# GpSimd's share of a gelu put ahead of table loads, and the window keys turned by TensorE instead of VectorE

### Which function is being tuned?

```python
# for each of the 8 batches; q: 4 tokens x 8 heads (2 kv heads x 4), HD = 64
h   = conv(cache_cmp[b], w1) + bias          # [k|v] halves, 255 blocks of 32 tokens, stride 16, hidden 128
out = gelu(h) @ w2                           # kc (key half), vc (value half)
p_c = softmax(q @ kc.T);  o_c = p_c @ vc     # compressed branch
idx = top_k(p_c.sum(heads) @ overlap, 16)    # which 64-token blocks to attend
o_s = softmax(q @ cache_slc[b].k.T, only blocks idx) @ cache_slc[b].v
o_w = softmax(q @ cache_win[b].k.T) @ cache_win[b].v      # the 512 most recent tokens
o   = g0 * o_c + g1 * o_s + g2 * o_w
```

### What does the change do?

1. GpSimd's list of work in one turn of the batch loop. Before: slc_load, four pair sums, four cmp_loads, the cubic of the value half's gelu, four cmp_loads, its product, four pair sums. After: slc_load, four pair sums, cubic, two cmp_loads, product, four cmp_loads, two pair sums, two cmp_loads, two pair sums. The operations are the same ones. The key half's gelu on VectorE is not touched.
2. The window's keys are no longer turned by VectorE. TensorE transposes them (window_turned, four 128x128 transposes into the unused bank 2), ScalarE copies the 512 columns to SBUF (KWT, in the space of PTS), and window_scores makes four products of full depth, after the batch's last inner. The signal sc_s, on which slc_load of the next batch and VectorE's masked wait, moves there with it.
3. VectorE adds the mask to the window's scores in one operation instead of three.
4. The semaphores q_blocks and grow4 are merged into s0_in and zs, so three engines wait for 49 transfers rather than 33 at the loop's start.

```diff
@@ -279,6 +279,7 @@
         o_ += C_ALL
         PTS = RZ[:, o_:o_ + PTW]
         o_ += PTW
+        KWT = PTS[:, 0:4 * P]
         kcT = rstd[:, 0:NSEG]
         hgx = RZ[:, o_:o_ + G * NSEG].rearrange("p (g n) -> p g n", g=G)
         o_ += G * NSEG
@@ -448,7 +449,7 @@
             sp.wait_ge(sem("zs"), R)
             for i in range(4):
                 for k in range(4):
-                    sp.dma_start(zR[i * 32:(i + 1) * 32, k, :, :], zS[k * 32:(k + 1) * 32, 0:R, :]).then_inc(sem("q_blocks"), 16)
+                    sp.dma_start(zR[i * 32:(i + 1) * 32, k, :, :], zS[k * 32:(k + 1) * 32, 0:R, :]).then_inc(sem("s0_in"), 16)
 
             for b in range(DB):
                 if b:
@@ -670,6 +671,16 @@
                 x = row_parts(b, k).rearrange("p e s g h n -> p e (g h) s n")
                 nc.gpsimd.tensor_tensor(row_sums(n).rearrange("p (x s n) -> p x s n", x=4, s=4), x[:, 0], x[:, 1], ALU.add).then_inc(sem("seg_sum"), 1)
 
+            def gelu_cubic(b, c):
+
+                pool.wait_ge(sem("cmp_sq"), 2 * b + c + 1)
+                nc.gpsimd.tensor_tensor(hgx, hgx, HXS[:, :, :], ALU.mult).then_inc(sem("cmp_poly"), 1)
+
+            def gelu_product(b, c):
+
+                pool.wait_ge(sem("cmp_tanh"), 2 * b + c + 1)
+                nc.gpsimd.tensor_tensor(hgx, hgx, HXS[:, :, :], ALU.mult).then_inc(sem("cmp_g"), 1)
+
             pool.wait_ge(sem("idx"), 4)
             for t in range(NTL):
                 pool.wait_ge(sem("nsa_scale"), t + 1)
@@ -679,7 +690,7 @@
                     nc.gpsimd.tensor_scalar(DG[t % 2][:, q, :], ident[:, :], pst[:, t % 2, 3, q:q + 1], None, ALU.mult).then_inc(sem("nsa_p"), 1)
                 if t < 8:
                     cmp_load(0, (t,))
-            pool.wait_ge(sem("s0_in"), 16 * 33)
+            pool.wait_ge(sem("s0_in"), 16 * 49)
             weight_sum(0)
             pair_sums_of(0, 0)
             pair_sums_of(0, 1)
@@ -691,29 +702,32 @@
             cmp_load(1, range(4))
             pair_sums_of(0, 4)
             cmp_load(1, range(4, 8))
-            for k in range(5, NX):
-                pair_sums_of(0, k)
+            pair_sums_of(0, 5)
+            pair_sums_of(0, 6)
+            pair_sums_of(0, 7)
             for b in range(1, DB):
                 pool.wait_ge(sem("v_copy"), 4 * b)
                 pool.wait_ge(sem("sc_s"), b)
                 slc_load(b)
                 for k in range(XR):
                     pair_sums_of(b, k)
+                gelu_cubic(b - 1, 1)
                 if b + 1 < DB:
                     pool.wait_ge(sem("cmp_mm"), NX * b)
-                    cmp_load(b + 1, range(4))
-                pool.wait_ge(sem("cmp_sq"), 2 * b)
-                nc.gpsimd.tensor_tensor(hgx, hgx, HXS[:, :, :], ALU.mult).then_inc(sem("cmp_poly"), 1)
+                    cmp_load(b + 1, range(2))
+                gelu_product(b - 1, 1)
                 if b + 1 < DB:
-                    cmp_load(b + 1, range(4, 8))
-                pool.wait_ge(sem("cmp_tanh"), 2 * b)
-                nc.gpsimd.tensor_tensor(hgx, hgx, HXS[:, :, :], ALU.mult).then_inc(sem("cmp_g"), 1)
-                for k in range(XR, NX):
-                    pair_sums_of(b, k)
-            pool.wait_ge(sem("cmp_sq"), 2 * DB)
-            nc.gpsimd.tensor_tensor(hgx, hgx, HXS[:, :, :], ALU.mult).then_inc(sem("cmp_poly"), 1)
-            pool.wait_ge(sem("cmp_tanh"), 2 * DB)
-            nc.gpsimd.tensor_tensor(hgx, hgx, HXS[:, :, :], ALU.mult).then_inc(sem("cmp_g"), 1)
+                    cmp_load(b + 1, range(2, 6))
+                pair_sums_of(b, 4)
+                pair_sums_of(b, 5)
+                if b + 1 < DB:
+                    cmp_load(b + 1, range(6, 7))
+                if b + 1 < DB:
+                    cmp_load(b + 1, range(7, 8))
+                pair_sums_of(b, 6)
+                pair_sums_of(b, 7)
+            gelu_cubic(DB - 1, 1)
+            gelu_product(DB - 1, 1)
 
             pool.wait_ge(sem("cmp_mm"), NX * DB)
             w = wslot1[S_F1 % RING].rearrange("p (a k) h c -> p a h k c", a=2)
@@ -1228,18 +1242,26 @@
                 if b:
                     pe.wait_ge(sem("pt_ev"), b * 3)
                     pe.wait_ge(sem("o_ev"), b * 2)
-                pe.wait_ge(sem("kt_t"), b * 5 + 5)
+                pe.wait_ge(sem("kt_t"), b * QG + QG)
                 for k in range(4):
                     for i in range(4):
                         for a_ in range(QG):
                             matmul(PS[group(a_), sc_banks[i], 0:8 * 32].rearrange("p (t n) -> p t n", t=8), qb[group(i), k, :],
                                    key_rows(a_, k)[group(i)], k == 0, k == 3)
-                for k in range(4):
-                    for i in range(4):
-                        for a_ in range(QG):
-                            matmul(PS[group(a_), sc_banks[i], 8 * 32:KW], qb[group(i), k, :], WBV[group(i), a_, 0, 32 * k:32 * k + 32],
-                                   k == 0, k == 3)
-                matmul(PS[:, 7, KW:KW + 2 * DS], q4, knew[:, :, :].rearrange("p a q -> p (a q)"), True, True).then_inc(sem("sc_s"), 1)
+
+            def window_turned(b):
+
+                pe.wait_ge(sem("win_in"), 48 * b + 48)
+                for a_ in range(QG):
+                    last = nc.tensor.transpose(PS[:, 2, a_ * P:(a_ + 1) * P], WBV[:, a_, 0, :], ident[:, :])
+                last.then_inc(sem("win_t"), 1)
+
+            def window_scores(b):
+
+                pe.wait_ge(sem("win_ev"), b + 1)
+                for a_ in range(QG):
+                    matmul(PS[group(a_), 7, 8 * 32:8 * 32 + WQ], q4[:, group(a_)], KWT[:, a_ * P:(a_ + 1) * P], True, True)
+                matmul(PS[:, 7, 8 * 32 + WQ:8 * 32 + WQ + 2 * DS], q4, knew[:, :, :].rearrange("p a q -> p (a q)"), True, True).then_inc(sem("sc_s"), 1)
 
             def importance(b):
 
@@ -1247,7 +1269,7 @@
                 matmul(PS[:, 4, 0:NSEG], rsum4[:, :, :].rearrange("p a r -> p (a r)"), PSC[0:ROWS, C_CMP:C_CMP + NSEG], True, True
                        ).then_inc(sem("imp"), 1)
 
-            pe.wait_ge(sem("s0_in"), 16 * 33)
+            pe.wait_ge(sem("s0_in"), 16 * 49)
             for b in range(DB):
                 for c in range(2):
                     outer(b, 4 * c)
@@ -1266,9 +1288,12 @@
                         if b:
                             turn(b - 1)
                         cmp_scores(b)
+                        window_turned(b)
                         block_scores(b)
                     outer(b, 4 * c + 3)
                     inner(b, 4 * c + 3)
+                    if c:
+                        window_scores(b)
                     if c == 0 and b:
                         cmp_values(b - 1)
                 importance(b)
@@ -1716,7 +1741,7 @@
                     nc.scalar.activation(VC[:, 8 * n:8 * n + 8, :], slc_rows[:, 8 * n:8 * n + 8, 1, :], ACT.Copy).then_inc(sem("v_copy"), 1)
 
             act.wait_ge(sem("zs"), 8)
-            act.wait_ge(sem("q_blocks"), 16 * 16)
+            act.wait_ge(sem("s0_in"), 16 * 49)
             for b in range(DB):
                 if b:
                     hidden_odd(b - 1, 1)
@@ -1739,6 +1764,8 @@
                 if b:
                     output(b - 1)
                 cmp_exponential(b)
+                act.wait_ge(sem("win_t"), b + 1)
+                nc.scalar.activation(KWT, PS[:, 2, :], ACT.Copy).then_inc(sem("win_ev"), 1)
                 values_kept(b, (2, 3))
             hidden_odd(DB - 1, 1)
             squared(DB - 1, 1)
@@ -2203,13 +2230,9 @@
 
             def keys_in(b, a_):
 
-                if a_ < QG:
-                    if a_ == 0:
-                        dve.wait_ge(sem("slc_in"), 16 * b + 16)
-                    keys = slc_rows[:, 8 * a_:8 * a_ + 8, 0, :]
-                else:
-                    dve.wait_ge(sem("win_in"), 48 * b + 48)
-                    keys = WBV[:, :, 0, :]
+                if a_ == 0:
+                    dve.wait_ge(sem("slc_in"), 16 * b + 16)
+                keys = slc_rows[:, 8 * a_:8 * a_ + 8, 0, :]
                 nc.vector.transpose(keys, keys).then_inc(sem("kt_t"), 1)
 
             def hidden_in(b, c):
@@ -2262,11 +2285,8 @@
             def masked(b):
 
                 dve.wait_ge(sem("sc_s"), b + 1)
-                for n in range(2):
-                    c = slice(2 * n * 32, 2 * (n + 1) * 32)
-                    nc.vector.tensor_tensor(PSC[:, c].rearrange("p (i n) -> p i n", i=2), PS[:, sc_banks[2 * n]:sc_banks[2 * n] + 2, 8 * 32:KW],
-                                            wpen[:, c].rearrange("p (i n) -> p i n", i=2), ALU.add).then_inc(sem("sc_ev"), 1)
-                nc.vector.tensor_tensor(PSC[:, WQ:WQ + 2 * DS], PS[:, 7, KW:KW + 2 * DS], wpen[:, WQ:WQ + 2 * DS], ALU.add).then_inc(sem("sc_ev"), 1)
+                new = slice(8 * 32, 8 * 32 + WQ + 2 * DS)
+                nc.vector.tensor_tensor(PSC[:, 0:WQ + 2 * DS], PS[:, 7, new], wpen[:, :], ALU.add).then_inc(sem("sc_ev"), 1)
```

(7 more changed lines are left out.)

### Where does the old version spend its time?

One profiled execution on the slowest core, in us unless ns is written; L12 is line 12 of the kernel. 1 busy time (PEld: TensorE's weight loads), 2 busy tenths in 40 slices (PEclk: granted clock), 3 DMA queues, 4 the chain that ended last, 5 costly groups with the idle time before them and its releaser, 6 DMA issues.

```text
span 1266.3 us, 21528 instructions
## 1 busy us (share of the span) xinstructions
PE 1159.3 (92%) x8726; PEld 912.6 (72%) x8726; DVE 723.0 (57%) x1544; ACT 318.7 (25%) x759; POOL 284.7 (22%) x333
## 2 busy tenths in 40 slices
PE   6999999788997898888889899899999999999996
PEld 3677776656766676676667678688887888878884
DVE  2653341897776667676776544555546454472335
ACT  2111110635662333333333321322111111100004
POOL 7200000247448434633562100200002000000000
PEclk8699999877999888898989999899999999999997
DMA  7733441347006635643663122512121221312202
GB/s 277 265 135 145 169 152 39 104 154 193 16 2 235 257 135 224 267 176 139 265 271 139 61 103 80 187 67 100 67 100 66 75 90 59 119 40 90 92 1 71
DMA packets 36850, 165.47 MB, mean 131 GB/s; under 512 B 4968, under 2 KB 15816, under 8 KB 27608
## 3 DMA queue, kind: packets, MB, share of 16 engines
q1 hardware_dynamic: 25304, 94.78, 20.6%
q0 software_dynamic: 11312, 69.38, 14.1%
q10 hardware_dynamic: 144, 0.04, 0.0%
HBM read 158.84 MB, written 9.24 MB: 133 GB/s over the span
## 4 chain that ended last, share of the span: by engine, by line
PE 73%; DVE 8%; POOL 7%; issue 5%; DMA 4%; ACT 2%; SPq 0%; POOLq 0%; ACTq 0%; DVEq 0%
PE PS L366 72%; POOL zreg L671 2%; DMA VX<-out_dram 2%; POOL sreg L650 1%; DMA ringreg<-in_slc_dram,idx 1%; POOL creg L650 1%; PE PS L1169 1%; DMA ptc<-in_ptab_dram 1%; POOL ptc L519 1%; POOL zreg L710 1%; ACT trunk L1809 1%; DVE w L2408 1%; DVE sreg L2456 1%; POOL zreg L706 1%; DVE sreg L2070 0%
## 5 line engine op out<-in xcount | busy, mean ns | idle before, releaser
L366 PE MATMUL PS<-mixreg,w 128*128 128x272 f32 (+1 forms) x596 | 139.8, 386 | 9.9 <-DVE mixreg L2065 4.2
L366 PE MATMUL PS<-creg,ringreg 128*128 128x272 f32 (+1 forms) x564 | 144.4, 400 | 2.5 <-ACT creg L1498 1.8
L366 PE MATMUL PS<-mixreg,ringreg 128*128 128x272 f32 (+1 forms) x532 | 132.4, 402 | 2.6 <-DMA ringreg<-in_w_o_dram 1.6
L366 PEld LDWEIGHTS PS<-mixreg,w 128*128 128x128 f32 x596 | 109.9, 194 | 32.4 <-issue 8.3
L366 PEld LDWEIGHTS PS<-creg,ringreg 128*128 128x128 f32 (+1 forms) x564 | 104.4, 187 | 32.5 <-issue 9.0
L366 PEld LDWEIGHTS PS<-mixreg,ringreg 128*128 128x128 f32 (+1 forms) x532 | 100.1, 191 | 25.5 <-DMA ringreg<-in_w_o_dram 2.0
L366 PE MATMUL PS<-zreg 128*32 128x128 f32 (+4 forms) x832 | 109.8, 330 | 8.7 <-POOL zreg L671 4.8
L366 PE MATMUL PS<-creg,w 128*128 128x256 f32 (+1 forms) x432 | 114.3, 413 | 0.0
L366 PEld LDWEIGHTS PS<-creg,w 128*128 128x128 f32 x432 | 86.5, 204 | 17.6 <-issue 3.1
L366 PEld LDWEIGHTS PS<-zreg 128*32 128x32 f32 (+2 forms) x832 | 74.8, 145 | 23.7 <-issue 5.7
L366 PE MATMUL PS<-mixreg,sreg 128*128 128x272 f32 x352 | 87.2, 395 | 0.0
(11 more groups left out here) (398 smaller groups left out, 1884.7 us busy)
## 6 DMA issues: line engine op xcount, KB each, us to landing
ringreg<-in_w_ada_dram SPq DMA_DIRECT2D x24, 1024.0 KB, 6.5
ringreg<-in_w_f_dram SPq DMA_DIRECT2D x22, 1024.0 KB, 4.8
ringreg<-in_w_in_dram SPq DMA_DIRECT2D x11, 1024.0 KB, 4.9
ringreg<-in_w_f_dram SPq DMA_DIRECT2D x8, 704.0 KB, 4.4
creg<-in_w_f_dram SPq DMA_DIRECT2D x8, 704.0 KB, 6.9
sreg<-in_win_dram SPq DMA_DIRECT2D x8, 512.0 KB
ringreg<-in_w_o_dram SPq DMA_DIRECT2D x4, 1024.0 KB, 9.0
out_dram<-in_win_dram SPq DMA_DIRECT2D x1, 4064.0 KB
```

The costliest lines, as they stand in the source:

```text
L366: return nc.tensor.matmul(o, lhsT, rhs, start=start, stop=stop, **kw)
```

### How fast was the old version?

| what | value |
|---|---|
| time, median of 3 runs | 1261.2 us (1259.56 to 1264.24) |
| the profiled execution's own time | 1268.03 us |
| its span in the trace | 1266.3 us |
| TensorE matmul busy | 1159.3 us, 92% |
| TensorE weight load busy | 912.6 us, 72% |
| VectorE busy | 723.0 us, 57% |
| ScalarE busy | 318.7 us, 25% |
| GpSimd busy | 284.7 us, 22% |
| mean granted TensorE clock | 0.937 of full |
| chain that ended last | PE 73%; DVE 8%; POOL 7%; issue 5%; DMA 4% |

### Faster or slower?

New time over old: 0.985, so faster.

The changed kernel takes 1242.2 us (median; 1241.19 to 1242.7 in three runs) against 1260.4 us for the kernel before in the same runs: a ratio of 0.985, interval 0.982 to 0.988. One further execution of the changed kernel was disturbed (the three others have a median of 1241.7 us) and, in the experiments, one of the kernel before was slow; neither is in a ratio, and the times of the kernel before given with the experiments leave the slow one out. Faster was right; the time is 6 us above the top of the range, and the gain less than half of the 46 us forecast.

What follows compares the result with a forecast made beforehand. TensorE was taken to set the batch loop's pace. Savings of 25 us (wait), 20 us (slow clock) and 7 us (window), together 52 us, less some 6 us for the later sc_s, gave 1215 us, range 1202 to 1236.

Steps and rivals of the forecast that it cites:

- GpSimd's new order takes away TensorE's wait for the gelu's product: Batch loop: TensorE's wait for GpSimd's last product of the value half's gelu goes nearly whole, 25 us.
- the slow stretches: TensorE's lowered clock in the 7 us after each product wait: six times 3.3 us, 20 us, goes too.
- The window's keys by TensorE save 7 us: 64 small products and issue waits, 2.3 us a batch, become four transposes and four products, 1.4 us: 7 us saved.
- The later sc_s: Batch loop: slc_load and pair sums come later, last table loads some 7 us later, VectorE may wait: 6 us back.
- The strongest way to the other side: Batches of 35 us leave late loads and last pair sums on the path; TensorE waits, clock falls: about 1270 us.

### Why the direction was right and the size wrong

**The main cause.** The change let GpSimd's run of four pair sums and a cubic, 6.2 us back to back, start beside VectorE's addition of the block scores. That addition reads two SBUF operands and was held until the run ended, 5.9 us at the median against 0.8 in the kernel before and 0.23 undisturbed. The block mask, the softmax and the turns of the next rows came as much later, and TensorE waited for those turns, 24.4 us in seven waits, and its granted clock fell behind each wait (to 0.50 in the 4 us behind one of them). With the operands of that chain moved to PSUM and nothing else changed but one 128x1 addition more a batch, the two operations on which the hold had fallen take 0.23 us each, those waits vanish, and the kernel takes 1211.1 instead of 1242.2 us. With GpSimd alone released earlier, by one signal, it takes 1204.7 us.

**GpSimd's new order takes away TensorE's wait for the gelu's product: right.** I forecast 25 us; the wait fell from 25.1 to 2.2 us. The new order alone, on the kernel before, took 1228.8 us against 1262.8.

**With the wait the slow stretches go, 20 us: wrong for this kernel.** The step assumed that no other wait would come in. In the 7 us behind each of the seven new waits the granted clock was 0.58 to 0.79, which by that measure costs about 15 us in all; behind the six old ones it was 0.51 to 0.76, about 16 us. So almost nothing was given back. The 20 us were also a little large: I took one of the slowest stretches for all six. With GpSimd released earlier the waits for the turns were 0.5 us in most batches, and the clock stayed at 1.00 through the loop up to 650 us.

**The window's keys by TensorE save 7 us: right in kind, undersized.** The small products and their issue waits (9.3 us in seven batches in the kernel before, none after) went. I took the saving as busy time and left out what it gives back in clock and in VectorE's slack: with GpSimd released early, adding the window part to the new order brings the ratio from 0.974 to 0.953, about 25 us. With the new order alone the clock still fell to 0.76 in the 7 us from the small products in three of the batches, behind their waits for issue; with both parts and the early signal it did not. Which share of the 25 us falls to which was not measured.

**The later sc_s, the signal on which GpSimd's next load and pair sums start, costs some 6 us: this is the step that failed.** I looked for its cost in late table loads and pair sums. In the loop no load stands among TensorE's or VectorE's waits. The cost came from the overlap of two engines: the signal also sets when GpSimd starts against VectorE. Put in alone, with the old order, the window part made the kernel slower, 1272.4 against 1262.8 us, since the product came later (47.3 us of waits for it). Together with the new order its price is 37 us (40 by the ratios) where I had taken back 6, the difference that an early signal for GpSimd alone brings. The row was there before the change: the addition took 1.35 us in the batch that I read, six times its undisturbed time, and ended with GpSimd's fourth sum. I passed over it.

**The strongest way to the other side** supposed waits as long as the old ones, for loads and last pair sums, and 1270 us. Waits did come back and the clock fell behind them, but through VectorE, and at 24.4 us instead of 25.1.

Without the long hold the time comes near the forecast 1215 us, at 1204.7 and 1211.1 us, but that is in part luck: the new order brought 34 us where 45 were forecast, and the window part then about 25 where 7 were.

### What carries over to other kernels?

When a change moves the moment at which GpSimd starts a run of elementwise work, list VectorE's SBUF-to-SBUF operations in that stretch and compare their time with the same operation undisturbed: a small one that takes many times its own time is being held, and it ends when GpSimd's run ends. Either start GpSimd earlier by a signal of its own (one early signal: 37 us here), or keep VectorE's short critical chains in PSUM (31 us here), the whole chain, as the hold otherwise falls on the next operation. Moving a semaphore's increment moves every engine that waits for it; give the engine that can start early a semaphore of its own.

### What did the runs show of the hardware?

- In these traces VectorE's hold lasts to the end of a back-to-back run of GpSimd instructions, not of the one that runs: 5.91 us through four sums and one product of 1.25 us each, 4.71 us where the run was the four sums alone (the old order with the late start), and 4.18 us when it began later in the longer run.
- It takes a one-input operation too, if it goes from SBUF to SBUF: a TENSOR_SCALAR of 128x65 took 4.18 us, and 0.23 us with its input in PSUM. The same page of the Trainium skill, "SBUF — State Buffer", section "Who interferes with whom", names tensor_scalar among the operations that can take the shared pair in a two-port mode; these two times agree. Copies of 32x1, MAX8 and MATCH_REPLACE8 beside the same run kept their 0.14, 0.21 and 0.20 us; copies with more in a row were held: one of 128x3 took 2.6 us beside two pair sums, and some of 32x2 up to 1.08 us beside the cubic in the kernel before, both 0.16 undisturbed.
- Other VectorE work is held in every kernel but one: of the two products of the key half's gelu (128x512, both operands in SBUF) one took 2.0 us on average in the kernel before and the other 1.9 us in the kernel after, against 0.65 undisturbed. No run freed it, so what it costs is open.
- A wait of TensorE can cost more than its length: behind seven waits of 1.94 to 2.33 us, in the kernel with the addition alone freed, eight products took 2.84 to 3.65 us; behind waits of 0.5 to 1.6 us they took 1.97. The length of the wait alone does not decide it: behind one of 2.30 us, in the kernel with the window's scores put back early, they took 1.97 us too, at a granted clock of 1.00.
